# Gated DeltaNet heads written out, with the next head's projections inside the present head's chain and the residual parked in DRAM

**Trace summary.** How to read it: one execution, slowest core, us unless ns; L and a number is a source line. 1 busy time by engine, 2 the same in 40 slices (tenths; PEclk the granted TensorE clock), 3 DMA queues, 4 the chain that set the end, 5 groups by cost and what they waited for, 6 DMA issues and landing times. The chain is left out here.

```text
span 6035.8 us, 80931 instructions
## 1 busy us (share of the span) xinstructions
PE 4678.0 (78%) x28258; PEld 4253.8 (70%) x28258; DVE 4238.1 (70%) x8062; ACT 1687.7 (28%) x2272; POOL 853.7 (14%) x548
## 2 busy tenths in 40 slices
PE   4667776766369999998677778777766469999998
PEld 3557676666358988997667667666766359899896
DVE  0455555359869999998555555655449869999998
ACT  0122222212443333333221112222112343333333
POOL 0000000001013333332000000000001013333332
PEclk8688888887689999999799889888987679999999
DMA  8101100101179999996000000000101179999996
GB/s 370 38 11 39 39 29 18 56 24 39 84 298 380 401 392 391 407 399 252 31 25 25 22 13 22 25 20 25 58 24 39 77 289 389 400 401 400 398 407 259
DMA packets 287044, 1058.96 MB, mean 175 GB/s; under 512 B 24176, under 2 KB 130928, under 8 KB 214256
## 3 DMA queue, kind: packets, MB, share of 16 engines
q0 software_dynamic: 73728, 536.90, 22.1%
q1 hardware_dynamic: 176240, 385.02, 17.4%
q10 hardware_dynamic: 36864, 134.23, 5.7%
HBM read 998.92 MB, written 57.15 MB: 175 GB/s over the span
## 5 line engine op out<-in xcount | busy, mean ns | idle before, releaser
L1923 POOL DMA_INDIRECT dense_ring<-in_peer_uv,rows x512 | 768.2, 1500 | 1842.5 <-DVE dense_total L2053 1246.2
L1937 PE MATMUL psum<-peer_in_hi,dense_u_hi 128*128 128x384 f32 x2048 | 691.4, 338 | 71.8 <-DVE dense_u_lo L2035 71.7
L1937 PE MATMUL psum<-peer_in_hi,dense_u_lo 128*128 128x384 f32 x2048 | 690.3, 337 | 0.0
L1937 PE MATMUL psum<-peer_in_lo,dense_u_hi 128*128 128x384 f32 x2048 | 688.9, 336 | 0.0
L2053 DVE SCALAR_TENSOR_TENSOR dense_total<-dense_ring,dense_scaled,dense_total 128x1024 f32<-128x1024 f32 x508 | 628.9, 1279 | 0.1
L2040 DVE SCALAR_TENSOR_TENSOR dense_ring<-dense_ring,tokens 128x1024 f32<-128x1024 f32 x512 | 623.3, 1217 | 0.0
L1948 PE MATMUL psum<-dense_v_hi,dense_a_hi 128*128 128x512 f32 x1536 | 599.7, 390 | 19.3 <-DVE dense_a_lo L2069 19.1
L1948 PE MATMUL psum<-dense_v_hi,dense_a_lo 128*128 128x512 f32 x1536 | 603.0, 393 | 0.0
L1948 PE MATMUL psum<-dense_v_lo,dense_a_hi 128*128 128x512 f32 x1536 | 602.6, 392 | 0.0
L1627 POOL TENSOR_TENSOR top_w_lo<-top_w,top_w_hi 128x1024 fp32r<-128x1024 f32 x32 | 85.3, 2684 | 3271.5 <-ACTq L1594 3271.5
L1937 PEld LDWEIGHTS psum<-peer_in_hi,dense_u_hi 128*128 128x128 f32 x2048 | 387.1, 189 | 85.8 <-DVE dense_u_lo L2035 76.3
(11 more groups left out here) (358 smaller groups left out, 9754.3 us busy)
## 6 DMA issues: line engine op xcount, KB each, us to landing
dense_u<-in_peer_u SPq DMA_DIRECT2D x256, 512.0 KB, 9.3
dense_v<-in_peer_uv ACTq DMA_DIRECT2D x256, 512.0 KB, 9.0
mod_w<-in_w_mod SPq DMA_DIRECT2D x24, 2048.0 KB, 16.4
gate_matrix<-gate_stage SPq DMA_DIRECT2D x12, 4096.0 KB, 11.2
dense_g<-gate_matrix SPq DMA_DIRECT2D x128, 384.0 KB, 12.7
gdn_w<-in_gdn_w_in SPq DMA_DIRECT2D x48, 512.0 KB, 3.3
ssd_w<-in_ssd_w_in SPq DMA_DIRECT2D x40, 512.0 KB, 3.3
top_w<-in_peer_w_q SPq DMA_DIRECT2D x32, 512.0 KB, 3.7
```

The lines of the kernel that those rows point to most:

```text
L1923: nc.gpsimd.indirect_dma_start(out=ring[:, s % RING], out_offset=None, in_=uv_dram, in_offset=bass.IndirectOffsetOnAxis(ap=rows[:, s // NG ...
L1937: last = nc.tensor.matmul(out, w[:, b, cut], parts[x][:, kt], start=(kt == 0 and m == 0), stop=(kt == KT - 1 and m == 2))
```

**Starting point.**

| | us |
|---|---|
| median of 3 runs | 6015.25 |
| lowest and highest run | 6010.32, 6016.29 |
| the profiled execution | 6037.57 |
| its span in the trace | 6035.8 |

**Reference program.**

```python
def gdn_mixer(h, w_in, conv_w, dt_bias, a_log, norm_g, w_out, s0_f, s0_b):
    proj = h @ w_in
    qkv = jax.nn.silu(short_conv(proj[..., :GDN_CONV_DIM], conv_w))
    z = proj[..., GDN_CONV_DIM:GDN_CONV_DIM + GDN_VW].reshape(b, n, GDN_HEADS, GDN_DV)
    ...
    q = l2norm(qkv[..., :GDN_QK].reshape(b, n, GDN_HEADS, GDN_DK)) * (GDN_DK ** -0.5)
    k = l2norm(qkv[..., GDN_QK:2 * GDN_QK].reshape(b, n, GDN_HEADS, GDN_DK))
    ...
    o_f, s_f = gdn_scan(q, k, v, beta[:, :, 0], g[:, :, 0], s0_f)
    o_b, s_b = gdn_scan(q[:, ::-1], k[:, ::-1], v[:, ::-1], beta[:, ::-1, 1], g[:, ::-1, 1], s0_b)
    o = rmsnorm(o_f + o_b[:, ::-1], norm_g) * jax.nn.silu(z)
    return o.reshape(b, n, GDN_VW) @ w_out, s_f, s_b
```

**Patch.** The loop over heads becomes eight written-out bodies. While head i runs its chain, TensorE also does the six projection tiles of head i+1, each cut into four quarters (two of eight row blocks each) put between the chain's own products; PSUM slot 3 is kept for them, and the chain uses the other three. The weight split moves from VectorE to ScalarE (high part) and GpSimd (low part). The lengths of q and k and of the output are summed into one column a chunk, inverted there, and spread again with a product against the identity; the root and the scaling of head i's output are done during head i+1. The second set of q, k and v, and the buffers of the convolution, lie in the place of the residual `k.x`, which is stored to DRAM before the heads and loaded again in the output projection, whose first weight loads are written ahead of its loop.

```diff
--- before.py
+++ after.py
 def out_projection_phase(k, name, w_dram, src, tiles, layer, kept=None):
+            for b in range(2):
+                sp.dma_start(w[:, b], w_dram[b]).then_inc(w_loaded[b], 16)
+            if kept is not None:
+                sp.dma_start(k.x[:], kept).then_inc(x_loaded, 16)
...
             low(1, 1)
+            if kept is not None:
+                dve.wait_ge(x_loaded, 16)
...
 def gdn_steps_phase(k, stats, kept):
+            sp.dma_start(kept, k.x[:]).then_inc(stored, 16)
+            sp.wait_ge(stored, 16)
...
 def gdn_heads_phase(k, parts, stats, y, gain):
+        spare = k.x[:].rearrange("p k t -> p (k t)")
+        qkv_odd = spare[:, 0:GCONV * T].rearrange("p (n t) -> p n t", t=T)
+        pre, tap = spare[:, GCONV * T:(GCONV + 1) * T], spare[:, (GCONV + 1) * T:(GCONV + 2) * T]
+        sq = spare[:, (GCONV + 2) * T:].rearrange("p (n t) -> p n t", t=T)
...
         def _(pe):
+            def project(j, t, part):
+                if j == GH:
+                    return
+                g = GTILES * j + t
+                if part == 0:
+                    pe.wait_ge(w_low, g + 1)
+                    use(("proj", j, t))
+                for kt in range(part * KT // QUARTERS, (part + 1) * KT // QUARTERS):
+                    last = three_passes(nc, ps[:, 3], (whi[:, g % NW, kt], wlo[:, g % NW, kt]),
+                                        (parts[0][:, kt], parts[1][:, kt]), kt == 0, kt == KT - 1)
+                if part == QUARTERS - 1:
+                    done(("proj", j, t), last)
+            def spread_columns(key, columns):
+                s = use(key)
+                for c in range(NC):
+                    last = nc.tensor.matmul(ps[:, s, cs(c)], columns[:, c:c + 1].to_broadcast([P, P]), k.c("ident"),
+                                            start=True, stop=True)
+                done(key, last)
+            for t in range(GTILES):
+                for part in range(QUARTERS):
+                    project(0, t, part)
...
                 for c in range(NC):
                     (transposes of chunk c)
+                    if c < QUARTERS:
+                        project(j, 0, c)
+                if i:
+                    out_sums(i - 1)
+                project(j, 1, 0)
+                project(j, 1, 1)
                 (kk and qk products)
+                project(j, 1, 2)
+                project(j, 1, 3)
                 for n in range(LEVELS):
                     (lx products of both directions)
+                    if 2 <= n <= 5:
+                        project(j, 2, n - 2)
+                    if n == LEVELS - 1:
+                        project(j, 3, 0)
                     (xt and xi products of both directions)
+                project(j, 3, 1)
                 for m in range(NS):
+                    tile, half = (3, 2) if m == 0 else (4 + (m - 1) // 2, 2 * ((m - 1) % 2))
+                    if m == 1 and j < GH:
+                        lengths(j)
                     (ks products)
+                    project(j, tile, half)
                     (vn products)
+                    project(j, tile, half + 1)
                     (kv products)
+                if i:
+                    out_spread(i - 1)
                 for v in range(GVT):
+                    out(i, v)
+                    if j < GH:
+                        unit_lengths(j, v)
...
         def _(act):
+            def high(g):
+                if g >= GH * GTILES:
+                    return
+                act.wait_ge(w_loaded, 16 * (g + 1))
+                nc.scalar.copy(whi[:, g % NW], w[:]).then_inc(w_high, 1)
+            def first_tap(j, t):
+                slots.wait(act, ("proj", j, t))
+                nc.scalar.copy(halves(pre), banked(ps[:, 3]))
+                nc.scalar.activation(halves(tap), banked(ps[:, 3]), ACT.Copy, scale=convw[:, j, t, 1:2])
...
                 for n in range(1, LEVELS):
                     (lx copies of both directions)
+                    if n == 1:
+                        silu(j, 0)
+                        first_tap(j, 1)
+                        high(g + 3)
+                    if n == 3:
+                        silu(j, 1)
+                        squares(j)
+                    if n == 5:
+                        first_tap(j, 2)
+                        high(g + 4)
+                    if n == 6:
+                        silu(j, 2)
...
+        @block.gpsimd
+        def _(pool):
+            for g in range(GH * GTILES):
+                pool.wait_ge(w_high, g + 1)
+                nc.gpsimd.tensor_tensor(wlo[:, g % NW], w[:], whi[:, g % NW].bitcast(F32), ALU.subtract
+                                        ).then_inc(w_low, 1)
...
         def _(dve):
+            def invert_out(i):
+                dve.wait_ge(oroot, i + 1)
+                nc.vector.reciprocal(rout[:], rout[:]).then_inc(ro_ready, 1)
+            def scale_out(i):
+                src, free = result(("spread", i))
+                nc.vector.tensor_tensor(y[:, GVT * i:GVT * (i + 1)], y[:, GVT * i:GVT * (i + 1)],
+                                        bcast(src[:, 0:T], 1, [P, GVT, T]), ALU.mult).then_inc(free, 1)
```

More of the change, by code:

```diff
@@ L1052, in gdn_heads_phase, with pairs @@
[L1052 to L1058, removed]
+    NS = len(steps) // 2
+    QUARTERS = 4
+    def pairs(m):
+        return steps[2 * m:2 * m + 2]
+    order = [(("proj", i, t), 3) for i in range(GH) for t in range(GTILES)]
+    order += [(("lengths", 0), 2), (("unit", 0, 0), 2), (("unit", 0, 1), 2)]
@@ new lines, in gdn_heads_phase @@
+    for i in range(GH):
+        j = i + 1
+        order += [(("g", i, 0), 2), (("g", i, 1), 0)] + [(("turn", i, c), 1) for c in range(NC)]
+        if i:
+            order += [(("osum", i - 1), 1)]
+        order += [(("kk", i), 2), (("qk", i), 0)]
+        for n in range(LEVELS):
+            if n:
+                order += [(("lx", i, n, 0), 0), (("lx", i, n, 1), 1)]
+            if n == 0:
+                order += [(("xt", i, n, 0), 1), (("xt", i, n, 1), 2)]
+            elif n < LEVELS - 1:
+                order += [(("xt", i, n, 0), 2), (("xi", i, n, 0), 0), (("xt", i, n, 1), 1), (("xi", i, n, 1), 2)]
+            else:
+                order += [(("xt", i, n, 0), 2), (("xt", i, n, 1), 0)]
+        for m in range(NS):
+            if m == 1 and j < GH:
+                order += [(("lengths", j), 2)]
+            order += [(("ks", i, dr, c), 1 + dr) for dr, c in pairs(m) if c != CTXC]
+            order += [(("vn", i, dr, c), dr) for dr, c in pairs(m)]
+            order += [(("kv", i, dr, c), 2 - 2 * dr) for dr, c in pairs(m) if c != last_of[dr]]
+        if i:
+            order += [(("spread", i - 1), 2)]
+        order += [(("o", i, 0), 0), (("o", i, 1), 1)]
+        if j < GH:
+            order += [(("unit", j, 0), 2), (("unit", j, 1), 2)]
@@ L1113, in _, with weights @@
         def _(sp):
-            sp.dma_start(convw_all[:], d["gdn_conv"]).then_inc(small, 16)
+            sp.dma_start(convw[:], d["gdn_conv"]).then_inc(small, 16)
             sp.dma_start(masks[:], d["levels"]).then_inc(small, 16)
[L1116 to L1126, removed]
+            def weights(g):
+                if g:
+                    sp.wait_ge(w_low, g)
+                sp.dma_start(w[:], d["gdn_w_in"][g]).then_inc(w_loaded, 16)
@@ L1127, in _ @@
+            for t in range(GTILES + 2):
+                weights(t)
+            for i in range(GH):
+                if i:
+                    sp.wait_ge(osq, GVT * i)
+                for dr, first in ((FWD, 0), (BWD, NC - 2)):
+                    sp.dma_start(state[:, dr, first], d["gdn_state"][2 * i + dr]).then_inc(init_loaded, 16)
+                if i + 1 < GH:
+                    for t in range(2, GTILES):
+                        weights(GTILES * (i + 1) + t)
                 for dr in range(2):
@@ L1129, in _ @@
                     sp.wait_ge(state_ready[dr], (NS - 1) * i + 2)
-                    sp.dma_start(d["gdn_out"][bass.ds(2 * i + dr, 1)].rearrange("o n p -> n (o p)"),
-                                 ctx_state[:, dr]).then_inc(ctx_stored, 16)
-            sp.wait_ge(ctx_stored, 32 * (GH + 1))
+                    sp.dma_start(d["gdn_out"][2 * i + dr], ctx_state[:, dr]).then_inc(ctx_stored, 16)
+                if i + 2 < GH:
+                    for t in range(2):
+                        weights(GTILES * (i + 2) + t)
@@ L1134, in _, with use @@
+            sp.wait_ge(ctx_stored, 32 * GH)
         @block.tensor
         def _(pe):
[L1136 to L1159, removed]
+            def use(key):
+                slots.claim(pe, key)
+                return slots.slot(key)
@@ new lines, in done @@
+            def done(key, last):
+                last.then_inc(slots.ready[slots.slot(key)], 1)
+            def project(j, t, part):
[10 more added lines that the diff above has]
+                    done(("proj", j, t), last)
@@ new lines, in lengths @@
+            def lengths(j):
```

(223 more changed lines are left out.)

266 lines of the change are left out of this document (111 added, 155 removed).

**Outcome.**

| | before | after |
|---|---|---|
| median, us | 6013.96 (4 runs) | 5855.78 (4 runs) |
| lowest and highest | 6010.32, 6016.29 | 5844.94, 5868.94 |
| the profiled execution, span | 6035.8 | 5852.3 |
| stretch of the heads in the trace | 1379.5 | 1220.5 |

What follows compares the result with a forecast made beforehand. It took each head's stages, run one after another with TensorE idle about 44 of 172 us, as the bound. 60 us, seven heads of 139, 100 and 15 give 1148, 231 less: 5785 us, between 5705 and 5875.

Steps and rivals of the forecast that it cites:

- Own chain of 109 us a head: In the DeltaNet heads: a head's 172 us less 48 for projections and 15 for the tail leaves 109 us.
- 12 of 42 us of quarters hidden: Next head's projection quarters on TensorE: 42 us a head, 12 counted as hidden in the chain, giving 139 us a head.
- The reasoning on places: Quarters between levels mostly lengthen the chain, as the wait comes behind them; quarters in the scan mostly fill hand-offs.
- 139 us a head: Forecast time of each of seven heads: own chain of 109 us, with 12 of 42 us of quarters hidden.
- The sum: Stretch of the heads: 60 us, seven heads of 139, a last head of 100, a tail of 15: 1148 us.
- the first head's exposed projections: At the start of the heads, projections with no earlier chain to run beside: 60 us.
- the last head with its tail: End of the heads: a last head of 100 us without quarters and a tail of 15 us.
- The loop's restart: At each head's end, restart of the loop over heads with 3.2 us of idle time, within the tail of about 15.
- parking the residual: Storing and reloading the residual around the heads should be covered.
- The case in which it would end slower: No quarter finds a gap and ScalarE's added 20 us a head lands on the chain: about 6030 us; chance 0.05.

**Why the size was missed and the direction was not.**

**The main cause.** The change gains 159 us (ratio 0.9735), as much as the stretch of the eight heads gets shorter (1379.5 to 1220.5 us), mainly because it closes idle time of TensorE: over seven heads the idle time falls from 43.7 to 19.8 us a head, while the busy time hardly moves (128.5 to 125.8). Runs split the gain. With the six projections put back into one block and everything else kept, the heads took 1290.8 us: 70 us come from the interleaving. A head's period is 11.6 us shorter interleaved than with the block: about 5 of these are idle time (25.0 to 19.8) and about 6.5 busy time, since the same products took 132.3 us with the block, at a mean granted clock of 0.93, and 125.8 interleaved, at 0.95. The other 89 us come from things that stood around it: the kernel before with only its loop written out has heads of 1317.8 us (62 us less), and with only its two long reciprocals cut short 1347.4 us (32 us less), 94 together, about what the block keeps. These figures of the heads are from one trace each; by the whole times the block keeps 75 us, the loop gives 42 and the reciprocals 20. The two were not tried together, and the kernel with the block differs in more than these two, so that they make up its gain is likely and not shown.

**Own chain of 109 us a head: the step that failed.** The forecast took a head's 172 us, subtracted 48 for the projections and 15 for the tail, and kept 109 as the chain. With seven eighths of the next head's projections left out, but all their helper work kept, a head takes 128.4 us; about 5.3 us of that are the remaining eighth (42.2/8), which leaves some 123 us for the chain if all of it is exposed. The subtraction treated all that goes with the projections as if it left the sequence with them. But the taps, the Silus, the sums and spreads of columns, the gating and GpSimd's split moved into the chain. The levels and the scan take 67.7 us with the projections in one block and 81.4 with most of their products left out. Two parts were measured, in one trace each: without GpSimd's split a head is 4.5 us shorter, without the outer taps 1.7. That the other helpers make up the rest is argued and not shown.

**12 of 42 us of quarters hidden: wrong in the other direction.** Leaving out 37 us of quarters a head shortened it by 17.2, so about 20 of 37 did not show. Not all of that was hidden in gaps: TensorE's busy time fell by 27.7 us and its idle time grew by 10.4, since at a mean granted clock of 0.87 instead of 0.95 the products that were left took longer. The reasoning on places held for two of three: in the levels, where TensorE's wait comes behind the quarter's place, 7.8 of 9.2 us showed; in the scan, where the hand-offs are, 5.1 of 15.4. The quarters at the head's start, ahead of the first level, were not treated on their own; there 2.5 of 12.3 showed, while ScalarE and VectorE make the decays. The two misses partly cancelled, which was luck: 139 us a head was forecast, 145.6 measured.

**The sum.** Of the 72 us by which the stretch of the heads (1220 against 1148) was missed, seven heads make 46 (7 x 6.6), the first head's exposed projections 14 (73.8 against 60) and the last head with its tail 12 (127 against 115). The 100 us that the forecast took for the last head without quarters has no working and does not fit its own chain of 109.

**The loop's restart was named, its price was not.** The forecast counted 3.2 us of idle time at the restart within the tail. Written out alone, the kernel before gains 61.7 us in its heads, 7.7 a head: VectorE's idle time without a releaser falls from 9.5 to 0.2 us in the head read, from 29 places to one. This gain makes the chain shorter, so the chain's miss above is there in spite of it. At each of the seven restarts in the trace the instruction queue q14 moved three packets, from 4.7 us before VectorE's first instruction to 0.5 after it (at 3264.3, 3266.8 and 3269.2 us for the restart that ended at 3268.8); over the heads it moved 39 in the loop and 20 written out. The Trainium skill, "Runtime: NRT & Kernel Launch", section "Instruction fetch mechanics", says that a taken branch out of the fetched window forces a fetch and names this as a reason to unroll; these packets and the restart's 3.2 us of idle time, gone in the written-out kernel, agree with that, while the 0.2 us at waits inside the body were seen in these traces alone.

**What was right.** The projections left the sequence, the waits for split weights (15.3 us a head) and for the first level (9.7 us) vanished, and parking the residual cost nothing that shows: 14.5 us before and 14.4 after from the first statistic of the decays to the heads, with the store in it, and 98.4 and 97.8 us for the output weights, with the reload. The case in which it would end slower, with no quarter hidden and 20 us of added ScalarE work on the chain, did not come near: a head would have to take 172 us. Its price was too high as well: the casts and first-tap copies came to 9.0 us a head, and ScalarE was busy for 40.3 us instead of 34.5. Nor does its sum come out: with the forecast's other terms, seven heads of 172 us give 1379 us, the time of the kernel before and not about 6030.

**What to carry to other kernels.**

When work is moved from a stage of its own into the gaps of a chain, price its helpers too: against the same kernel with the projections in one block, 47.7 us left the sequence (63.2 to 15.5 us between the scan and the next head) and 34 us came back in the head's start, its levels and its scan, about half of it from TensorE's own products. Place the pieces where the engine that does them would otherwise wait: pieces in the scan and at the head's start cost a fifth to a third of their time, those between the levels' products over four fifths. When work is left out to price it, look at the granted clock of what is left: here 37 us of products were taken out and the busy time fell by 27.7. And look for idle time without a releaser in a hardware loop of few passes before restructuring: writing the loop out took 62 us off the heads in the trace, and about 42 off the whole time, with an edit of one line an engine.

**What the runs showed of the hardware.**

- In the hardware loop VectorE started 29 instructions of one head late with nothing released meanwhile, 0.15 to 0.56 us at 28 of them and 3.16 us at the restart (3.1 to 3.4 over seven restarts); written out, one was left.
- VectorE's work on SBUF can be held up for the whole of a subtraction on GpSimd: a scaling of 128x256 that takes 0.35 us took 2.53 us beside a subtraction of 2.39 us that began 0.01 us earlier, and the product with the level masks of 128x640 averages 1000 ns in the changed kernel and 825 ns without GpSimd's split. The Trainium skill, "SBUF — State Buffer", section "Who interferes with whom", calls the shared port pair an exclusive lock that the first to issue holds for its whole instruction; the trace agrees.
- In the first head, where no chain runs beside the projections, they come every 8.9 us (VectorE's taps at 2910.56, 2919.34 and 2928.21 us) against 7.04 us a tile in the written-out kernel before: all six use one PSUM slot, which ScalarE has to read twice (a tile of q, k or v) before the next tile may begin. With the later heads' projections in one block and two slots, two tiles that follow each other directly in the two slots are 7.04 us apart (VectorE's taps at 3087.98 and 3095.02 us, and at 3105.82 and 3112.86), which speaks for the slot; the first head was not tried with two.
- The same twenty products of k·k and q·k took 2.4 us in the changed kernel, at a granted clock of 1.00 (2.4 GHz), and 4.3 us with the projections in one block, where the clock had fallen to 0.50 (1.2 GHz) after TensorE had waited three times for ScalarE, 0.6, 0.6 and 3.3 us.
